# A hybrid recurrent layer on eight cores: border tokens' convolution once per head, sample convolution straight from PSUM

## The chip, the cores and the metric

The program runs on the 8 cores of one Trainium2 chip. Each core computes one prompt sequence of 2048 tokens and 16 sample sequences of 8 tokens (2176 tokens in all); the cores exchange nothing. The time is that of the slowest core, in device microseconds. The engines of a core are TensorE (PE in the rows; PEld is its weight load), VectorE (DVE), ScalarE (ACT), GpSimd (POOL) and SyncE (SP), which issues most DMAs.

## The reference

The layer normalises x, multiplies by w_in and runs two branches, RG-LRU and gated DeltaNet, whose outputs are merged and projected. What matters here is the causal convolution of width 4 in front of the DeltaNet branch's q, k and v:

```python
def causal_depthwise_conv(x, buf, w):
    T = x.shape[1]
    xp = jnp.concatenate([buf.astype(x.dtype), x], axis=1)
    y = sum(xp[:, i:i + T] * w[i].astype(x.dtype) for i in range(CONV_W))
    return y, xp[:, xp.shape[1] - (CONV_W - 1):]

qkv, gdn_conv_new = causal_depthwise_conv(gdn_qkv, gdn_conv_buf, gdn_conv_w)
qkv = jax.nn.silu(qkv).astype(jnp.float32)
```

For the prompt the buffer is zero; for the samples it is the last 3 rows of the old state. The last 3 inputs are an output (the new state). After it, q and k are l2-normalised, and the delta rule runs over chunks.

## The kernel before

Channels lie on the partitions and tokens along the free dimension. Prompt tokens come in segments of 512, so a head (128 channels each of q, k, v and gate) has four segments, s = 0 to 3. A software pipeline of 36 slots t goes over 32 prompt segments (8 heads times 4) and two sample units (t = 16 and 33, four heads each). Within a slot each engine runs a hand-written list of stages of several segments at once (t, t - 1, t - 2 ...) and of the LRU branch, three segments ahead. There is no scheduler: the order on each engine is that of the calls in pe_program, act_program, dve_program, pool_program and sp_program, and engines meet at semaphores.

In a slot TensorE makes the products z of segment t with the weights of k, q and v (pe_z0 and pe_z1, j = 1, 0, 2), those of the gate for segment t - 2, 128 columns zs of the sample tokens for one of q, k, v or gate (pe_zs; j = 1, 0, 2, 3 for s = 0, 1, 2, 3), and the two LRU products (pe_l0, pe_l1). All of these share two PSUM banks in turn (pe_z_take); a product waits for whatever releases the product before it in the same bank. Other banks: 2 for short uses one after another (m_rel), 3 for the doubling steps a and b, 4 and 5 for pairs (k0_rel, k1_rel), 6 and 7 for the state recurrence.

The convolution of a segment: ScalarE multiplies z by the last tap into the tile cv (act_tap), VectorE adds the taps 0, 1, 2 from PSUM (dve_conv, L1613). The first three tokens of a segment need the last three of the segment before: dve_conv copies these into zc (L1619), which also releases the bank; GpSimd computes their part fx in five small operations (pool_fx, L2033 to L2039), and VectorE makes the first three columns with it (L1609). Then ScalarE's silu gives kqP and vfP.

The sample convolution: ScalarE copies zs into zpS (act_scp, L1170), whose rows hold 3 old and 8 new tokens for each of 16 sequences; the next slots' VectorE calls dve_sc make the four taps from it into cvS (L1636, then three times L1639) and copy the new state into stgS (L1644). The four calls stand apart: the first at the end of slot t, the others in slot t + 1 between taps of the main convolution. ScalarE's silu of cvS follows in slot t + 1 (act_sils). For the gate (s = 3) there is no convolution, only a copy and a silu. Old states are put into zpS before the loop, in 24 copies (L1538).

What is around it in a slot: pool_sqk squares k, pe_ssk sums it, dve_rk makes nbr from it (L1655 to L1663), pool_gB (L2131) scales the decay by nbr, pe_pk multiplies k and q, dve_p0 (L1687) makes p0, pool_y1 (L2140) makes the first iterate y1, pe_nT transposes it, dve_nA (L1708) makes nA, and the steps a, r, b, e follow in the next slot. GpSimd also makes kd, li, lo (from the LRU's scan L1851 on VectorE), qt and lb between sqk and y1. The state recurrence is a chain of WS (TensorE), vn (VectorE, L1720), KV (TensorE), s32 (VectorE, L1732), s16 (ScalarE), four times a slot.

## Time and profile before

| | us |
|---|---|
| median of 3 runs | 1333.23 |
| lowest and highest run | 1333.11, 1382.45 |
| profiled execution | 1331.56 |
| its span (slowest core, core 3) | 1329.7 |
| spans of the 8 cores | 1318.5 to 1329.7 |
| busy: TensorE, VectorE, ScalarE, GpSimd | 1054.9, 876.3, 845.9, 759.1 |

The profile is of one execution on the slowest core. The slot loop runs from about 107 us to somewhat beyond 929 us; ahead of it stand the norm, old states and row transposes, behind it a tail of sample states and the merge. The granted clock of TensorE, its mean over the span, is 0.923 of full speed on that core. A row of the timeline gives the start from the span's start, the duration, and in brackets how long the engine sat idle before it and who ended that. Most slots are 22 to 29 us long. In the rows the tile ps is PSUM, s_ stands before each SBUF tile's name.

### The profile page before, as it was taken

What the parts mean: (1) busy time and instruction counts of PE and PEld (TensorE: products, weight loads), DVE (VectorE), ACT (ScalarE), POOL (GpSimd) and SP (SyncE); (2) the same over time, 40 slices, a digit from 0 to 9 for tenths busy, and PEclk for the clock granted to TensorE, in tenths of its full rate; (3) what the DMA queues carried; (4) which work ended last, traced back from release to release, by engine and by line L of the source; (5) the groups of instructions that cost most, each with busy time, mean ns of one, the idle gap of its engine ahead of it and who ended that gap; (6) DMA issues with size and microseconds to landing.
All of it is one profiled execution on the core that took longest, in us unless ns stands there. A gap on an engine that the chain in (4) does not pass through costs nothing.

```text
span 1329.7 us, 28629 instructions; the slowest of 8 cores (1318.5 to 1329.7 us)
## 1 busy us (share of the span) xinstructions
PE 1054.9 (79%) x7379; PEld 605.7 (46%) x7379; DVE 876.3 (66%) x1814; ACT 845.9 (64%) x1616; POOL 759.1 (57%) x945
## 2 busy tenths in 40 slices
...
GB/s 210 173 7 46 46 87 37 83 65 41 90 49 61 71 92 53 76 81 88 62 114 82 78 65 44 107 81 87 74 131 218 200 163 64 111 64 96 95 83 77
DMA packets 90187, 118.15 MB, mean 89 GB/s; under 512 B 8521, under 2 KB 62921, under 8 KB 88754
## 3 DMA queue, kind: packets, MB, share of 16 engines
...
## 4 chain that ended last, share of the span: by engine, by line
PE 46%; issue 16%; DVE 13%; ACT 11%; POOL 8%; DMA 4%; DVEq 1%; POOLq 1%; ACTq 0%; SPq 0%
PE ps L983 18%; PE ps L575 5%; PE ps L1003 4%; PE ps L582 4%; DVE s_cv L1613 4%; DVE s_rw L1714 2%; DMA s_xt<-xp 2%; PE ps L914 2%; PE ps L732 2%; PE ps L741 2%; ACT L1292 2%; ACT s_yT L1252 2%; DMA s_gx<-go_scratch 1%; ACT s_rs L1292 1%; ACT s_cv L1128 1%
## 5 line engine op out<-in xcount | busy, mean ns | idle before, releaser
L1613 DVE SCALAR_TENSOR_TENSOR s_cv<-ps,s_vecs,s_cv 128x509 f32<-128x509 f32 (+2 forms) x288 | 213.1, 740 | 19.9 <-ACT s_cv L1128 17.2
L575 PE MATMUL ps<-s_xn,s_gw 128*128 128x512 bf16 x512 | 143.6, 406 | 38.9 <-DVE s_zc L1619 22.4
L1714 DVE TENSOR_TENSOR s_rw<-ps,s_p2I 128x512 bf16<-128x512 f32 x196 | 134.1, 684 | 35.1 <-PE ps L732 34.4
L1252 ACT CAST s_yT<-ps 128x512 bf16<-128x512 f32 x192 | 111.8, 582 | 51.7 <-PE ps L741 51.1
L582 PE MATMUL ps<-s_xn,s_gw 128*128 128x512 bf16 x512 | 139.3, 397 | 1.8 <-ACT s_wT L1268 1.3
L983 PE MATMUL ps<-s_xn,s_mw 128*128 128x512 bf16 (+2 forms) x640 | 126.4, 351 | 12.7 <-DMA s_mw<-mw_scratch 12.7
L1901 DVE SCALAR_TENSOR_TENSOR s_ms<-s_ms,ps 128x512 f32<-128x512 f32 (+2 forms) x80 | 47.6, 607 | 133.1 <-PE ps L983 124.1
L2285 POOL TENSOR_TENSOR s_mgd<-s_ms 128x512 bf16<-128x512 f32 (+2 forms) x40 | 44.0, 1104 | 133.3 <-DVE s_ms L1901 133.3
L2296 POOL TENSOR_TENSOR s_yt<-s_yt,s_xr 128x1024 f32<-128x1024 f32 x17 | 40.0, 2355 | 113.2 <-DVE s_yt L1916 113.2
L732 PE MATMUL ps<-s_nA,s_yT 128*128 128x128 bf16 x768 | 75.7, 222 | 32.4 <-ACT s_yT L1252 29.5
L1442 ACT ACTIVATE s_ms<-ps 128x512 f32<-128x512 f32 (+2 forms) x80 | 40.2, 533 | 95.9 <-PE ps L983 95.7
L1916 DVE SCALAR_TENSOR_TENSOR s_yt<-s_yt,s_ssD,s_npb 128x1024 f32<-128x1024 f32 x17 | 22.6, 1328 | 112.6 <-ACT s_ssD L1072 112.6
L983 PEld LDWEIGHTS ps<-s_xn,s_mw 128*128 128x128 bf16 x640 | 63.1, 99 | 69.8 <-issue 16.6
L1128 ACT ACTIVATE s_cv<-ps,s_vecs 128x509 f32<-128x509 f32 (+1 forms) x96 | 65.8, 687 | 43.6 <-PE ps L582 43.2
L741 PE MATMUL ps<-s_yT,s_rw 128*128 128x128 bf16 x768 | 77.0, 225 | 11.2 <-DVE s_rw L1714 10.7
L732 PEld LDWEIGHTS ps<-s_nA,s_yT 128*128 128x128 bf16 x768 | 53.6, 99 | 70.2 <-issue 47.9
L609 PE MATMUL ps<-s_xn,s_lw 128*128 128x512 bf16 x256 | 69.8, 397 | 15.8 <-ACT s_lsg L1422 15.4
L575 PEld LDWEIGHTS ps<-s_xn,s_gw 128*128 128x128 bf16 x512 | 45.3, 102 | 81.3 <-issue 52.3
L1810 DVE SCALAR_TENSOR_TENSOR s_xc<-ps,s_vecs,s_xc 128x509 f32<-128x509 f32 (+2 forms) x96 | 71.3, 743 | 3.6
L1455 ACT COPY s_yt<-ps 128x512 f32<-128x512 f32 x34 | 19.8, 586 | 83.8 <-PE ps L1003 83.8
L2093 POOL TENSOR_TENSOR s_kg<-s_k,s_egc 128x512 bf16<-128x512 bf16 x34 | 35.6, 1048 | 61.4 <-ACT s_k L1236 61.4
L983 PE MATMUL ps<-s_lx,s_mw 128*128 128x512 bf16 (+2 forms) x320 | 66.9, 353 | 2.5 <-DMA s_gx<-go_scratch 2.5
...
## 6 DMA issues: line engine op xcount, KB each, us to landing
...
```

The lines of the kernel that those rows point to most:

```text
L575: e.matmul(self.bank(b), lhsT=self.gw[h % 2][j][:, k, :], rhs=self.xn[:, k, s * 512:s * 512 + 512], start=(k == 0), stop=False)
L582: ins = e.matmul(self.bank(self.z_bank[(j, q)]), lhsT=self.gw[h % 2][j][:, k, :], rhs=self.xn[:, k, s * 512:s * 512 + 512], start=False, s ...
L609: e.matmul(self.bank(b), lhsT=self.lw[g % 2][j][:, k, :], rhs=self.xn[:, k, s * 512:s * 512 + 512], start=(k == 0), stop=False)
L732: ins = e.matmul(self.bank(3)[:, c * 128:(c + 1) * 128], lhsT=y[:, c, :], rhs=nA[:, c, :], start=True, stop=True)
L741: ins = e.matmul(self.bank(3)[:, c * 128:(c + 1) * 128], lhsT=self.rw[0][:, c, :], rhs=y[:, c, :], start=True, stop=True)
L983: ins = e.matmul(self.bank(b)[:, 0:n], lhsT=self.mw[c][:, j, k, :], rhs=x, start=(k == 0), stop=(k == KC - 1))
L1003: ins = e.matmul(self.bank(b), lhsT=self.mgd[s % 2][:, k, o * 128:(o + 1) * 128], rhs=self.wout16[:, k, hf * 512:(hf + 1) * 512], start=(k ...
L1128: e.activation(out=self.cv[j][0][:, a:512], in_=self.bank(self.z_bank[(j, q)])[:, a:512], func=AF.Identity, scale=self.vecs[:, blk:blk + 1 ...
L1252: e.copy(out=self.pick(self.yT, self.yTS, q)[:], in_=self.bank(3).rearrange(G3, t=128)).then_inc(*self.y_ok.up((q, k)))
L1613: ins = e.scalar_tensor_tensor(out=out[:, sh:512], in0=z[:, 0:512 - sh], scalar=w, in1=out[:, sh:512], op0=ALU.mult, op1=ALU.add)
L1714: e.tensor_tensor(out=self.rw[0][:], in0=self.bank(3).rearrange(G3, t=128), in1=self.p2I[:].unsqueeze(1).broadcast_to([128, 4, 128]), op=A ...
L1810: ins = e.scalar_tensor_tensor(out=xc[:, sh:512], in0=z[:, 0:512 - sh], scalar=wc(i), in1=xc[:, sh:512], op0=ALU.mult, op1=ALU.add)
```

## The change

Border tokens. Once per head (in the slot of s = 0) TensorE computes z of the 6 tokens around each of the three inner segment borders again, for q, k and v (pe_zh: 24 matmuls of 18 columns into bank 2). VectorE copies them to the tile zh (dve_zh), and GpSimd computes the whole convolution of the first three tokens of segments 1 to 3 from them in seven operations (pool_fo). For s = 1 to 3 pool_fx only copies three columns into cv, in two calls (q and k at the top of the slot, v later); dve_conv starts at column 3 and has no three-column instruction and no copy to zc any more. The z bank is released by the last tap. The copy of the last three columns for the state output (s = 3) stays and moves ahead of the last tap.

Sample tokens. ScalarE multiplies zs by the last tap into cvS instead of copying it to zpS. VectorE then copies the new state from PSUM, adds the old states' part hoS, and adds the taps 2, 1, 0 from PSUM with 112, 96 and 80 columns: five instructions in one block behind dve_rk(t), in the same slot. So the bank of zs is held until the last of them (scv_ok). For the gate ScalarE's silu reads PSUM itself, and the bank is held until then (sils_ok). act_sils stands now behind silu(t, 0) of the same slot. The old states' part is made before the loop for all 24 blocks by GpSimd (pool_hoS: five operations on up to 1152 columns, from the tile oldz that three VectorE copies fill instead of 24); SyncE waits for it before the loop's first row DMAs. Some tiles change places in SBUF (edge, few, yt, xr).

```diff
@@ pe_z_take: what gives a z bank back
-        b, before = self.pe_z_take((j, q), (self.sil_ok[3] if j == 3 else self.zc_ok[j], q))
+        b, before = self.pe_z_take((j, q), (self.sil_ok[3] if j == 3 else self.cv_ok[j], q))
-        b, before = self.pe_z_take(("s", q), (self.scp_ok, q))
+        b, before = self.pe_z_take(("s", q), (self.sils_ok if j == 3 else self.scv_ok, q))
@@ TensorE, in the slot after pe_ls
+            self.pe_zh(e, t)
+        for j in range(3):
+            for k in range(KC):
+                x = self.xn[:, k, 509:2045].rearrange("p (b t) -> p b t", t=512)[:, :, 0:6]
+                ins = e.matmul(self.bank(2)[:, 18 * j:18 * j + 18], lhsT=self.gw[h % 2][j][:, k, :], rhs=x, start=(k == 0), stop=(k == KC - 1))
+        ins.then_inc(*self.ph_ok.up(h))
@@ ScalarE: the sample silu moves behind silu(t, 0); the sample copy
-            self.act_sils(e, t - 1)
             self.act_scp(e, t)
...
             self.act_silu(e, t, 0)
+            self.act_sils(e, t)
-        e.copy(out=self.zpS[:, 8 * j + h, :].rearrange("p (s t) -> p s t", t=11)[:, :, 3:11],
-               in_=self.bank(self.z_bank[("s", q)])[:, 0:128].rearrange("p (s t) -> p s t", t=8)).then_inc(*self.scp_ok.up(q))
+        e.activation(out=self.cvS[:], in_=self.bank(self.z_bank[("s", q)])[:, 0:128], func=AF.Identity, scale=self.vecs[:, w:w + 1]).then_inc(
+            *self.scp_ok.up(q))
@@ VectorE: the prompt's convolution
-            if s:
-                e.wait_ge(self.fx_ok.s, self.fx_ok[q])
-                w3 = V_GCW + 3 * 24 + 8 * j + h
-                t.of(e.scalar_tensor_tensor(out=out[:, 0:3], in0=z[:, 0:3], scalar=self.vecs[:, w3:w3 + 1], in1=self.fx[:, j, :],
-                                            op0=ALU.mult, op1=ALU.add))
+        if i == 2 and s == 3:
+            e.tensor_copy(out=self.stg_gc[:, 8 * j + h, :], in_=z[:, 509:512])
+        a = 3 if s else sh
+        ins = e.scalar_tensor_tensor(out=out[:, a:512], in0=z[:, a - sh:512 - sh], scalar=w, in1=out[:, a:512], op0=ALU.mult, op1=ALU.add)
-        dst = self.stg_gc[:, 8 * j + h, :] if s == 3 else self.zc[:, j, :]
-        e.tensor_copy(out=dst, in_=z[:, 509:512]).then_inc(*self.zc_ok[j].up(q))
+    def dve_zh(self, e, q):
+        e.tensor_copy(out=self.zh, in_=self.bank(2)[:, 0:54].rearrange("p (j i) -> p j i", i=18)).then_inc(*self.zh_ok.up(h))
@@ VectorE: the sample convolution, in one block after dve_rk(t)
+        e.wait_ge(self.scp_ok.s, self.scp_ok[q])
+        e.tensor_copy(out=self.stgS[:, row, :].rearrange("p (s i) -> p s i", i=3), in_=z[:, :, 5:8])
+        v = t.of(e.tensor_tensor(out=out[:, :, 0:3], in0=out[:, :, 0:3], in1=self.hoS[:, row, :].rearrange("p (s i) -> p s i", i=3), op=ALU.add))
+        for i in (2, 1, 0):
+            w = V_GCW + i * 24 + row
+            e.wait_ge(t.s, v)
+            ins = e.scalar_tensor_tensor(out=out[:, :, 3 - i:8], in0=z[:, :, 0:5 + i], scalar=self.vecs[:, w:w + 1], in1=out[:, :, 3 - i:8],
+                                         op0=ALU.mult, op1=ALU.add)
+            if i:
+                v = t.of(ins)
+        ins.then_inc(*self.scv_ok.up(q))
@@ GpSimd: pool_fx is two copies, pool_fo once per head (s = 0), pool_hoS once
+        v = t.of(e.tensor_tensor(out=f, in0=z(0), in1=w(0), op=ALU.mult))
+        for i in range(1, 4):
+            u = t.of(e.tensor_tensor(out=ft, in0=z(i), in1=w(i), op=ALU.mult))
+            e.wait_ge(t.s, max(u, v))
+            ins = e.tensor_tensor(out=f, in0=f, in1=ft, op=ALU.add)
+            if i < 3:
+                v = t.of(ins)
+                e.wait_ge(t.s, v)
+        ins.then_inc(*self.fo_ok.up(h))
...
+        e.tensor_copy(out=self.cv[:, j, 0:3], in_=self.fo[:, j, 3 * s - 3:3 * s]).then_inc(*self.fx_ok.up((q, v)))
```

VectorE, slot 13 (s = 1) around the three instructions that make nbr (in the changed kernel the tile few holds rr and nbr); before:

```order
L1613 SCALAR_TENSOR_TENSOR s_cv_0<-ps,s_vecs,s_cv_0 128x511 [waits dve_step]
L1619 COPY s_zc<-ps 128x3
L1720 TENSOR_SCALAR s_vn<-ps,s_nbr 128x128 [waits ws_ok]
L1714 TENSOR_TENSOR s_rw<-ps,s_p2I 128x512 [waits a_ok]
L1639 SCALAR_TENSOR_TENSOR s_cvS<-s_zpS,s_vecs,s_cvS 128x128 [waits dve_step]
L1644 COPY s_stgS<-s_zpS 128x48
L1732 SCALAR_TENSOR_TENSOR s_s_0<-s_s_0,s_eglb,ps 128x128 [waits kv_ok,s16_ok]
L1655 TENSOR_SCALAR s_t_0<-ps 128x4 [waits nk_ok,ssk_ok]
L1657 RECIPROCAL s_rr<-s_t_0 128x4 [waits t1_ok]
L1663 TENSOR_TENSOR s_nbr<-s_rr,s_nbeta 128x4 [waits gB_ok,dve_step]
L1851 SCALAR_TENSOR_TENSOR s_lh<-s_la,s_lh,s_lb 128x512 [waits lo_ok,lsc_ok,lb_ok]
```

and in the changed kernel:

```order
L1762 SCALAR_TENSOR_TENSOR s_s_0<-s_s_0,s_eglb,ps 128x128 [waits kv_ok,s16_ok]
L1637 SCALAR_TENSOR_TENSOR s_cv<-ps,s_vecs,s_cv 128x509 [waits dve_step] x2
L1750 TENSOR_SCALAR s_vn<-ps,s_few 128x128 [waits ws_ok]
L1744 TENSOR_TENSOR s_rw<-ps,s_p2I 128x512 [waits a_ok]
L1762 SCALAR_TENSOR_TENSOR s_s_0<-s_s_0,s_eglb,ps 128x128 [waits kv_ok,s16_ok]
L1685 TENSOR_SCALAR s_t_0<-ps 128x4 [waits nk_ok,ssk_ok]
L1687 RECIPROCAL s_few<-s_t_0 128x4 [waits t1_ok]
L1693 TENSOR_TENSOR s_few<-s_few,s_nbeta 128x4 [waits gB_ok,dve_step]
L1666 COPY s_stgS<-ps 128x48 [waits scp_ok]
L1667 TENSOR_TENSOR s_cvS<-s_cvS,s_hoS 128x16x3
L1671 SCALAR_TENSOR_TENSOR s_cvS<-ps,s_vecs,s_cvS 128x16x7 [waits dve_step]
L1671 SCALAR_TENSOR_TENSOR s_cvS<-ps,s_vecs,s_cvS 128x16x6 [waits dve_step]
L1671 SCALAR_TENSOR_TENSOR s_cvS<-ps,s_vecs,s_cvS 128x16x5 [waits dve_step]
```

The sample tap and copy ahead of nbr are gone, and the five instructions of the same slot's sample convolution stand behind nbr, ahead of the LRU scan.

TensorE, slot 13, from the sample product zs (128 columns) to z of v (weights gw_2, 512 columns), with the semaphores that each waits for; before:

```order
L596 MATMUL ps<-s_xn,s_gw_0 128x128 [waits zc_q_ok,d_gw1]
L596 MATMUL ps<-s_xn,s_gw_0 128x128 x7
L801 MATMUL ps<-s_vn,s_kd 128x128 [waits vn_ok]
L802 MATMUL ps<-s_aqk,s_vn 128x128
L609 MATMUL ps<-s_xn,s_lw_1 128x512 [waits silg_ok,d_lw1]
L609 MATMUL ps<-s_xn,s_lw_1 128x512 x3
L769 MATMUL ps<-s_v_0,s_yT 128x128 [waits s32_ok]
L741 MATMUL ps<-s_yT,s_rw 128x128 [waits r_ok]
L741 MATMUL ps<-s_yT,s_rw 128x128 x3
L575 MATMUL ps<-s_xn,s_gw_2 128x512 [waits scp_ok,d_gw1]
L575 MATMUL ps<-s_xn,s_gw_2 128x512 x3
```

and in the changed kernel:

```order
L615 MATMUL ps<-s_xn,s_gw_0 128x128 [waits cv_q_ok,d_gw1]
L615 MATMUL ps<-s_xn,s_gw_0 128x128 x7
L820 MATMUL ps<-s_vn,s_kd 128x128 [waits vn_ok]
L821 MATMUL ps<-s_aqk,s_vn 128x128
L628 MATMUL ps<-s_xn,s_lw_1 128x512 [waits silg_ok,d_lw1]
L628 MATMUL ps<-s_xn,s_lw_1 128x512 x3
L788 MATMUL ps<-s_v_0,s_yT 128x128 [waits s32_ok]
L760 MATMUL ps<-s_yT,s_rw 128x128 [waits r_ok]
L760 MATMUL ps<-s_yT,s_rw 128x128 x3
L579 MATMUL ps<-s_xn,s_gw_2 128x512 [waits scv_ok,d_gw1]
L579 MATMUL ps<-s_xn,s_gw_2 128x512 x3
```

The order is the same; zs waits for the last tap instead of the copy, and z of v for the sample convolution (scv_ok) instead of ScalarE's copy (scp_ok).

GpSimd, slot 12 (s = 0), from the square of k to kd, in the changed kernel (edge holds zh, fo and its scratch):

```order
L2128 TENSOR_TENSOR s_sqk<-s_kqP 128x512 [waits ssk_ok,silk_ok]
L2111 TENSOR_SCALAR s_fxl<-s_zcl,s_vecs 128x3 [waits lzc_ok]
L2112 TENSOR_SCALAR s_fxlt<-s_zcl,s_vecs 128x2
L2113 TENSOR_SCALAR s_fxlt<-s_zcl,s_vecs 128x1
L2115 TENSOR_TENSOR s_fxl<-s_fxl,s_fxlt 128x2 [waits pool_step]
L2117 TENSOR_TENSOR s_fxl<-s_fxl,s_fxlt 128x1 [waits pool_step]
L2084 TENSOR_TENSOR s_edge<-s_edge,s_vecs 128x3x9 [waits zh_ok]
L2086 TENSOR_TENSOR s_edge<-s_edge,s_vecs 128x3x9
L2088 TENSOR_TENSOR s_edge<-s_edge 128x3x9 [waits pool_step]
L2086 TENSOR_TENSOR s_edge<-s_edge,s_vecs 128x3x9 [waits pool_step]
L2088 TENSOR_TENSOR s_edge<-s_edge 128x3x9 [waits pool_step]
L2086 TENSOR_TENSOR s_edge<-s_edge,s_vecs 128x3x9 [waits pool_step]
L2088 TENSOR_TENSOR s_edge<-s_edge 128x3x9 [waits pool_step]
L2167 TENSOR_TENSOR s_kd<-s_k_0,s_kdc 128x512 [waits kv_ok,k16_ok]
```

The seven operations on edge are new; before, kd stood right behind the last operation on fxl.

## Rows read from the trace of the kernel before

**Rows 1.** Slot loop: length, busy us (count) PE PEld DVE ACT POOL, clock, DMA

```profile
107.00:929.00 822.00, 646.89 (x5123) 375.77 (x5123) 718.06 (x1515) 651.38 (x1265) 623.96 (x812) 0.96 0.42 71
```

**Rows 2.** Who waited for line L1619: us in total, times

```profile
  PE ps L575: 33.2, 29
  PE ps L596: 10.2, 22
```

**Rows 3.** Timeline, slot 13: start, duration (us), engine, line, operation, [idle before]

```profile
410.16 1.27 POOL L2218 TENSOR_TENSOR s_lb<-s_lb,s_lm 128x512 f32<-128x512 f32 x1 [0.97 <-ACT s_lm L1412]
...
410.80 0.78 DVE L1639 SCALAR_TENSOR_TENSOR s_cvS<-s_zpS,s_vecs,s_cvS 128x128 f32<-128x128 f32 x1
...
417.30 0.25 ACT L1170 COPY s_zpS<-ps 128x128 f32<-128x128 f32 x1
...
417.82 0.17 DVE L1663 TENSOR_TENSOR s_nbr<-s_rr,s_nbeta 128x4 f32<-128x4 f32 x1
...
417.88 1.02 PE L575 MATMUL ps<-s_xn,s_gw 128*128 128x512 bf16 x4
...
418.14 2.05 POOL L2131 TENSOR_TENSOR s_gB<-s_gI,s_nbr 128x512 f32<-128x512 f32 x1 [1.50 <-DVE s_nbr L1663]
```

**Rows 4.** VectorE groups by form: count, busy us, mean ns, idle before

```profile
L1639 DVE SCALAR_TENSOR_TENSOR s_cvS<-s_zpS,s_vecs,s_cvS 128x128 f32<-128x128 f32 x72 | 48.0, 667 | 0.0
...
L1732 DVE SCALAR_TENSOR_TENSOR s_s<-s_s,s_eglb,ps 128x128 f32<-128x128 f32 x120 | 41.1, 342 | 10.7 <-PE ps L802 9.9 <-issue 0.3
...
L1609 DVE SCALAR_TENSOR_TENSOR s_cv<-ps,s_vecs,s_fx 128x3 f32<-128x3 f32 x72 | 15.3, 213 | 0.3 <-issue 0.3
...
L1619 DVE COPY s_zc<-ps 128x3 f32<-128x3 f32 x72 | 10.7, 149 | 0.0
L1636 DVE TENSOR_SCALAR s_cvS<-s_zpS,s_vecs 128x128 f32<-128x128 f32 x24 | 9.9, 412 | 0.0
L1644 DVE COPY s_stgS<-s_zpS 128x48 f32<-128x48 f32 x24 | 9.3, 387 | 0.0
```

**Rows 5.** Timeline, before the loop and in slot 0

```profile
85.18 2.84 DVE L1538 COPY s_zpS<-ps 128x48 f32<-128x48 f32 x24
...
117.58 1.91 PE L575 MATMUL ps<-s_xn,s_gw 128*128 128x512 bf16 x4
...
117.88 0.27 ACT L1170 COPY s_zpS<-ps 128x128 f32<-128x128 f32 x1 [2.70 <-PE ps L596]
```

**Rows 6.** Timeline, slot 12 (a head starts)

```profile
391.53 1.60 DVE L1613 SCALAR_TENSOR_TENSOR s_cv<-ps,s_vecs,s_cv 128x510 f32<-128x510 f32 x2
...
395.15 0.48 DVE L1663 TENSOR_TENSOR s_nbr<-s_rr,s_nbeta 128x4 f32<-128x4 f32 x1
...
395.33 1.02 PE L575 MATMUL ps<-s_xn,s_gw 128*128 128x512 bf16 x4
```

**Rows 7.** Timeline, before the loop: eight matmuls of 16 columns

```profile
80.11 0.41 PE L500 MATMUL ps<-s_wba,s_xn 128*128 128x16 bf16 x8
```

**Rows 8.** Timeline, slot 13: first and last of the five start-column operations

```profile
405.99 0.20 POOL L2033 TENSOR_TENSOR s_fx<-s_zc,s_vecs 128x9 f32<-128x9 f32 x1
...
407.00 0.19 POOL L2039 TENSOR_TENSOR s_fx<-s_fx,s_fxt 128x3 f32<-128x3 f32 x1
```

**Rows 9.** Timeline, slot 10 (two rows), then slot 11

```profile
343.95 1.04 POOL L2064 TENSOR_TENSOR s_sqk<-s_kqP 128x512 bf16<-128x512 bf16 x1 [1.24 <-ACT s_kqP L1145]
...
356.80 0.64 POOL L2140 TENSOR_SCALAR_AFFINE_SELECT s_yT<-s_p 128x512 bf16<-128x512 bf16 x1
...
373.70 1.02 PE L575 MATMUL ps<-s_xn,s_gw 128*128 128x512 bf16 x4
...
378.50 0.68 DVE L1687 TENSOR_TENSOR s_p<-ps,s_gB 128x512 bf16<-128x512 f32 x1
...
380.03 0.64 POOL L2140 TENSOR_SCALAR_AFFINE_SELECT s_yT<-s_p 128x512 bf16<-128x512 bf16 x1
```

**Rows 10.** Instructions on the tile zpS: duration ns min/median/max, first and last start

```profile
L1636 DVE TENSOR_SCALAR s_cvS<-s_zpS,s_vecs x24: 275/278/1333, 127.5 to 885.1; 128x128 f32<-128x128 f32 x24
```

156 lines of the change are left out of this document (93 added, 63 removed).

## The prediction, made blind

> **What bounds the kernel now.** I read the page first, then the busy time of the loop, then the waits, then the timeline of four slots. VectorE is the densest engine: in the slot loop it is busy 718.06 of 822.00 us, ScalarE 651.38, TensorE 646.89, GpSimd 623.96 [rows 1]. None is full, so no engine bounds the loop alone: a slot is a ring of waits that goes through all four. Two of its links touch the change. First, TensorE waits for the small copy of the last three convolution columns (L1619), because that copy gives the PSUM bank back: 33.2 us in 29 waits of the z matmuls and 10.2 us in 22 waits of the sample matmuls [rows 2]. Second, the z products use only two banks in turn. In every slot the order is z(k), z(q), z(gate), zs, l1, z(v), l0, so z(v) takes the bank that zs used and waits for zs's release. Today that release is ScalarE's copy, and it is early: in slot 13 the copy ends at 417.55 and z(v) starts at 417.88, right behind TensorE's other work [rows 3].
>
> I number slots by t; a head starts at s = 0 (slots 0, 4, 8, 12, 17 ...), and each head has s = 0 to 3. The sample conv of q, k, v falls on s = 0, 1, 2; s = 3 is the gate, without conv.
>
> **VectorE's ledger.** Removed: 72 three-column starts (15.3 us), 72 copies into zc (10.7), 72 sample taps (48.0), 24 first taps (9.9), 24 copies into stgS (9.3) [rows 4] and 24 copies of old states (2.8) [rows 5]: 96 us. Added: 24 stgS copies from PSUM, at the 0.2 us of such a 128x48 copy [rows 5]: 4.8; 24 adds of 128x48 with both inputs in SBUF, never seen here: between 0.2 us (the same size, free) and 1.1 us (behind one whole GpSimd operation, as below), I take 0.5: 12; 72 taps of 112, 96 and 80 columns from PSUM, bounded by 0.21 us (three columns) and 0.342 (128 columns, L1732), I take 0.32: 23 [rows 4]; 8 copies zh: 1.6; 3 copies of 384 columns at about 0.5: 1.5. Sum 43, so VectorE loses 53 us of busy time.
>
> Little of that is on the path as it stands. Where a sample tap stood between two dependent taps of the main conv, it filled the gap that the semaphore between them needs: taps 2 and 3 of q in slot 12, without it, take 1.60 us; in slot 13 the tap beside GpSimd's 1.27 us operation lasts 0.78 us and costs about 0.5, an undisturbed one (0.34) costs about 0.06 [rows 3, 6]. So a removed tap is worth 0.06 to 1 us, not 0.667.
>
> The tap of slot 13 starts at 410.80 and ends at 411.58, while GpSimd's operation ran from 410.16 to 411.43 [rows 3]: VectorE with both inputs in SBUF stands until GpSimd is through. The Trainium skill, SBUF — State Buffer, section "SBUF: two separate sides", says that the port shared by the two is a lock held for the whole instruction, taken by the first to start; gB starts 0.15 us after nbr ends [rows 3]. By that rule it blocks the new add until gB ends, and each sample conv would last almost 1 us longer than by my sum.
>
> **What the new conv costs where it stands.** It is one block behind nbr: copy, add, three taps, each waiting for the one before. A dependent VectorE instruction starts about 0.1 us after the one before. So 0.1 + 0.3 + 0.1 + 0.33 + 0.1 + 0.31 + 0.1 + 0.29 = about 1.65 us, 2.5 if the add is blocked. Only then may z(v) start (for s = 3: after ScalarE's silu of q and the gate's silu). Behind z(v) on TensorE stand the value transposes, WS, z(v)'s second half, a5, KV, l1 and pk, so S's update, the scan's successors and p0 wait for them.
>
> s = 1 (slot 13). The removed work lets nbr end about 1.2 us before 417.99. But the conv also needs ScalarE's scaled copy, behind a ScalarE queue without idle time: it ends at about 417.35 (0.2 earlier, since the sample silu left its place). Conv 417.4 to 419.2, z(v) at 419.2 instead of 417.88: +1.3. GpSimd's chain and TensorE's idle time before nT take part of it; about +0.9 reaches the next slot. Times 8: +7.
>
> s = 0 (slot 12). Nothing is saved ahead of nbr, since the slot before was the gate's. nbr ends at 395.63; conv to about 397.3; z(v) 397.3 instead of 395.33: +2.0 [rows 6]. TensorE adds 24 matmuls of 18 columns. 8 matmuls of 16 columns take 0.41 us [rows 7], 24 then at most 1.2, I take 0.85; they push a3 and so r3 and vn by 0.2 to 0.5. GpSimd adds seven 27-element operations in a chain (pool_fo) ahead of kd, gB, lo, qt, lbx and y1. The old chain of five took from 405.99 to 407.19, 1.2 us [rows 8]; a dependent one follows the last after about 0.35, so seven take 2.1 us; 0.5 is absorbed. y1 comes 1.6 us later, and with it nT and nA. Both ways give +1.6. Slot 0 is apart; times 7: +11.
>
> s = 2 (slot 10). Here the path goes from sqk (343.95) to y1 (356.80) through GpSimd without a pause, weight DMAs included [rows 9]. What VectorE gains ahead of nbr (about 2.5 us) pays for the conv; z(v) moves by about 0.2. GpSimd gets one small copy more there: +0.15, times 8: +1.
>
> s = 3 (slot 11). VectorE gains about 2.5 us ahead of nbr and pays nothing; nbr goes to about 372.0, and GpSimd's chain is ahead by 1.3. But z(v) waits for silu(q) and the gate's silu on ScalarE and moves only from 373.70 by about -0.2, and p0 (378.50) with it, so y1 goes from 380.03 to 379.0 and nA is earlier by 0.4 [rows 9]. Times 8: -3.
>
> Start. Old-state copies: 3 instead of 24 (2.84 us, [rows 5]), 0.6 us of it on the path, as the gate's softplus ends soon after. pool_hoS (3456 elements in five operations, some 8 us at GpSimd's 1.27 us for 512 [rows 3]) lies under the row transposes and row DMAs, which leave it 10 us; without that cover it would cost its excess, up to 8. In slot 0 z(v) (117.58) waits for a conv that can't start before 118.15 [rows 5] and lasts 1.65: +2.3. Together +1.7.
>
> Late slots. The first sample tap stands on the path near the slot's start, and three times it is blocked for about 1 us (0.28 free, 1.33 at most [rows 10]): -3.
>
> Sum: 7 + 11 + 1 - 3 + 1.7 - 3 = about +15 us. The profiled execution took 1331.6 us (span 1329.7 and 1.9 around it), so 1346.6 for it, and 1348 against the median of 1333.2. I say 1347.
>
> **Rivals.** (A) VectorE is the real bound. For it: 87% of the loop, and 43 us of TensorE waits on L1619, which vanish (the bank comes back 0.15 us and the sample tap earlier). Against: ScalarE has no idle time from the table load to the sample copy, and z(v)'s wait is new. If half of the 53 us reach the end, 1306; all, 1280. It decides where TensorE's z(v) does not wait for the conv.
> (B) Gains and costs cancel: slots s = 2 and 3 pass on 1 us more than I give them (-16), so 1320 to 1338.
> (C) The bank wait goes through in full: each of 24 conv slots is longer by 1.65 us: +40, with slot 0 among them and no gain elsewhere, 1373. The lock of the skill's SBUF page is part of this case; with its 2.5 us, 24 slots would give +60, 1393.
> (D) The change does what it says but the zh and fo chains are hidden and only the bank wait counts: 1340; it lies in my own range.
>
> **How the numbers follow.** Forecast with D (1338 to 1360): 0.43. B: 0.27. A: 0.12, of which 0.09 is faster by over 2% (under 1306.6). C: 0.18, all but 0.01 of it slower by over 2% (over 1359.9), with 0.02 from the forecast's own edge: 0.19. Within 2%, about what a measurement of this kernel tells from no change: 0.72. The range leaves out 0.09 of A below and 0.1 of C above: 1310 to 1373.
>
> **What would show it.** Right: TensorE's z(v) line gets a wait for VectorE's last sample tap of 0.5 to 2 us in slots of s = 0 to 2, and for the sample silu in s = 3; waits on the zc copy are gone; VectorE's busy time in the loop falls by some 50 us, its idle time grows; slots of s = 0 are longer by 1 to 2.5 us; pool_fo lasts about 2.1 us. Wrong: z(v) starts without a wait, or the s = 0 slots get no longer, or the new add is never blocked and the front of a slot turns out to follow VectorE (then A or B); an add over 1 us everywhere gives C.

## The result, and the profile after

The changed kernel takes 1355.2 us (median), the kernel before 1333.17 in the same runs: 1.0172 times as long, with a 95% interval of 1.014 to 1.0204. The interval's upper end lies just beyond 2%. Its profiled execution has a span of 1353.5 us on the slowest core, against 1329.7. Some executions run in a slower state (one of the four here took 1429.23 us), and every ratio compares the others alone.

I measured both kernels by one mark in each slot, the start of nT (TensorE, L737 now, L718 before), and by the start of sqk (GpSimd, L2128, L2064). From sqk to nT is the second part of a slot, from there to the next sqk the first. The row of s = 0 also holds the sample unit of slot 16 (22.2 us before, 22.0 after).

| sums over the loop, us | before | after | difference | predicted |
|---|---|---|---|---|
| first sqk | 115.3 | 115.6 | +0.3 | +1.7 |
| slots of s = 0 | 197.2 | 216.9 | +19.7 | +11 |
| slots of s = 1 | 187.2 | 186.7 | -0.5 | +7 |
| slots of s = 2 | 208.2 | 210.2 | +2.0 | +1 |
| slots of s = 3 | 198.2 | 197.1 | -1.1 | -3 |
| first sqk to last nT | 790.8 | 810.9 | +20.1 | |
| behind the last nT | 423.5 | 427.0 | +3.5 | 0 |

(The late slots' -3 of the prediction has no line of its own. Of the +1.7 for the start, -0.6 was meant ahead of the first sqk and +2.3 for slot 0, which came out at +0.03. The time behind the last nT differs as much between the eight cores of one execution: 417.5 to 426.7 before, 420.0 to 427.1 after.)

Waits of TensorE's z matmuls after the change (us in total, times, longest). These answer to [rows 2]:

```profile
PE ps L579 <- DVE s_cvS L1671: 34.2, 21, 2.6
...
PE ps L579 <- DVE s_cv L1637: 15.6, 26, 1.0
...
PE ps L579 <- ACT s_sgS L1222: 11.4, 7, 1.6
```

The 33.2 us behind the copy of L1619 are gone. In their place z waits 34.2 us for the sample convolution and 11.4 for the gate's sample silu, and 15.6 for the last tap of the main convolution. The groups of the new instructions (count, busy, mean ns, idle before):

```profile
L1667 DVE TENSOR_TENSOR s_cvS<-s_cvS,s_hoS 128x48 f32<-128x48 f32 x24 | 8.1, 338 | 0.0
L1671 DVE SCALAR_TENSOR_TENSOR s_cvS<-ps,s_vecs,s_cvS 128x112 f32<-128x112 f32 x24 | 8.0, 334 | 2.5
```

The taps of 96 and 80 columns take 7.6 and 7.2 us, so the three sum to 22.8 us (23 predicted), the add to 8.1 (12).

A head's first slot, slot 12, after the change. The first edge operation starts at 399.64, the last at 401.76, and sqk and nT frame the part that matters:

```profile
397.10 1.04 POOL L2128 TENSOR_TENSOR s_sqk<-s_kqP 128x512 bf16<-128x512 bf16 x1 [1.28 <-ACT s_kqP L1166]
...
399.64 0.24 POOL L2084 TENSOR_TENSOR s_edge<-s_edge,s_vecs 128x27 f32<-128x27 f32 x1
...
400.44 0.20 DVE L1667 TENSOR_TENSOR s_cvS<-s_cvS,s_hoS 128x48 f32<-128x48 f32 x1
...
400.75 1.16 DVE L1671 SCALAR_TENSOR_TENSOR s_cvS<-ps,s_vecs,s_cvS 128x112 f32<-128x112 f32 x3
...
401.96 2.02 POOL L2167 TENSOR_TENSOR s_kd<-s_k,s_kdc 128x512 bf16<-128x512 bf16 x1
...
402.16 1.02 PE L579 MATMUL ps<-s_xn,s_gw 128*128 128x512 bf16 x4 [1.75 <-DVE s_cvS L1671]
...
410.52 0.38 PE L737 MATMUL ps<-s_idb,s_yT 128*128 128x128 bf16 x4 [0.53 <-POOL s_yT L2204]
```

And the same frame before (the rows between are [rows 6]):

```profile
392.00 1.04 POOL L2064 TENSOR_TENSOR s_sqk<-s_kqP 128x512 bf16<-128x512 bf16 x1 [1.28 <-ACT s_kqP L1145]
...
394.56 1.05 POOL L2103 TENSOR_TENSOR s_kd<-s_k,s_kdc 128x512 bf16<-128x512 bf16 x1
...
403.05 0.38 PE L718 MATMUL ps<-s_idb,s_yT 128*128 128x128 bf16 x4 [0.61 <-POOL s_yT L2140]
```

Before, kd starts 2.56 us behind sqk; now seven operations stand ahead of it, it starts 4.86 us behind, and gB, lo, qt, lbx and y1 follow without idle time. (kd lasts 2.02 us, beside VectorE's scan; before, gB stood beside the scan and lasted 1.94, so this us is paid in both.) nT starts 13.42 us behind sqk instead of 11.05, +2.37. From sqk to y1 each of the seven slots of s = 0 behind slot 0 grew by 2.28 to 2.38 us. z(v) waits for the sample convolution: 5.06 us behind sqk instead of 3.33, +1.73.

Slot 13 (s = 1) after, then before; z(v) of before is in [rows 3]:

```profile
421.48 1.04 POOL L2128 TENSOR_TENSOR s_sqk<-s_kqP 128x512 bf16<-128x512 bf16 x1 [1.28 <-ACT s_kqP L1166]
...
426.79 1.02 PE L579 MATMUL ps<-s_xn,s_gw 128*128 128x512 bf16 x4 [1.61 <-DVE s_cvS L1671]
...
433.84 0.33 PE L737 MATMUL ps<-s_idb,s_yT 128*128 128x128 bf16 x3 [1.76 <-ACT s_rs L1318]
```

```profile
413.94 1.04 POOL L2064 TENSOR_TENSOR s_sqk<-s_kqP 128x512 bf16<-128x512 bf16 x1 [1.24 <-ACT s_kqP L1145]
...
425.09 0.38 PE L718 MATMUL ps<-s_idb,s_yT 128*128 128x128 bf16 x4 [1.92 <-POOL s_yT L2140]
```

z(v) is 5.31 us behind sqk instead of 3.94 (+1.37), and nT 12.36 instead of 11.15 (+1.21), now released by ScalarE's rs, which is late because z(v) was. So an undisturbed slot of s = 1 did become longer by what the prediction said. But the other slots of s = 1 before were not undisturbed. In slot 9 of before a second sample tap, beside GpSimd's operation, lasted three times its time, and the slot was 1.1 us longer than slot 13:

```profile
322.24 0.98 DVE L1639 SCALAR_TENSOR_TENSOR s_cvS<-s_zpS,s_vecs,s_cvS 128x128 f32<-128x128 f32 x1
```

The loop as a whole, before and after (length, busy us of PE, PEld, DVE, ACT, POOL, granted clock, DMA), and one short stretch of after, slot 9 behind z(v):

```profile
115.33:906.16 790.83, 631.96 (x5001) 366.50 (x5002) 700.98 (x1483) 633.87 (x1232) 611.97 (x798) 0.97 0.42 71
```

```profile
115.65:926.52 810.87, 639.88 (x5169) 372.55 (x5170) 668.88 (x1348) 630.18 (x1225) 601.66 (x782) 0.96 0.38 69
332.50:335.80 3.30, 3.30 (x28) 1.94 (x26) 2.91 (x6) 2.12 (x4) 3.26 (x4) 1.00 0.39 53
```

VectorE is busy 668.9 us instead of 701.0 in a longer loop, which is 32 us less and not the forecast 53.

### The profile page after: what moved, and what is told of

Its sections match the earlier page's. It is cut to its first block, busy times and chain, and to the rows that moved or that the text cites. A ratio compares the mean times of both kernels' runs of the same rounds, so it can differ in the third digit from the quotient of the medians.

```text
span 1353.5 us, 28905 instructions; the slowest of 8 cores (1343.3 to 1353.5 us)
## 1 busy us (share of the span) xinstructions
PE 1067.9 (79%) x7571; PEld 615.5 (45%) x7571; DVE 844.8 (62%) x1657; ACT 842.1 (62%) x1608; POOL 757.8 (56%) x934
## 3 DMA queue, kind: packets, MB, share of 16 engines
q1 hardware_dynamic: 78002, 92.71, 26.5%
## 4 chain that ended last, share of the span: by engine, by line
PE 50%; issue 14%; DVE 12%; ACT 12%; POOL 7%; DMA 4%; DVEq 1%; ACTq 0%; POOLq 0%; SPq 0%
PE ps L1002 17%; PE ps L579 6%; PE ps L586 5%; PE ps L1022 4%; DVE s_cv L1637 3%; PE ps L751 2%; ACT L1318 2%; PE ps L933 2%; DMA s_xt<-xp 2%; ACT s_yT L1278 2%; PE ps L760 2%; DVE s_rw L1744 2%; DVE s_cvS L1671 1%; PE ps L635 1%; ACT s_rs L1318 1%
## 5 line engine op out<-in xcount | busy, mean ns | idle before, releaser
L1637 DVE SCALAR_TENSOR_TENSOR s_cv<-ps,s_vecs,s_cv 128x509 f32<-128x509 f32 (+2 forms) x288 | 213.4, 741 | 22.4 <-ACT s_cv L1147 16.1
L579 PE MATMUL ps<-s_xn,s_gw 128*128 128x512 bf16 x512 | 143.1, 405 | 66.6 <-DVE s_cvS L1671 34.2
L628 PE MATMUL ps<-s_xn,s_lw 128*128 128x512 bf16 x256 | 70.5, 401 | 18.6 <-ACT s_lsg L1448 18.5
L635 PE MATMUL ps<-s_xn,s_lw 128*128 128x512 bf16 x256 | 70.6, 401 | 0.0
```

Source lines behind the costliest of these rows:

```text
L579: e.matmul(self.bank(b), lhsT=self.gw[h % 2][j][:, k, :], rhs=self.xn[:, k, s * 512:s * 512 + 512], start=(k == 0), stop=False)
L628: e.matmul(self.bank(b), lhsT=self.lw[g % 2][j][:, k, :], rhs=self.xn[:, k, s * 512:s * 512 + 512], start=(k == 0), stop=False)
L635: ins = e.matmul(self.bank(self.z_bank[("l%d" % j, r)]), lhsT=self.lw[g % 2][j][:, k, :], rhs=self.xn[:, k, s * 512:s * 512 + 512], start= ...
L1637: ins = e.scalar_tensor_tensor(out=out[:, a:512], in0=z[:, a - sh:512 - sh], scalar=w, in1=out[:, a:512], op0=ALU.mult, op1=ALU.add)
```

## The experiments

Ratios are to the kernel before, with 95% intervals. "Half-clock time" is twice (1 - granted clock) times the length from first sqk to last nT, as a mean over the eight cores of the profiled execution; the two levels of the clock are 1.2 and 2.4 GHz. The profile of e7 is of an execution of 1340.92 us, in which cores 2 and 3 have 95 and 81 us at half clock and the other six 47 to 64; that of e10 is of one of 1372.38 us, whose excess lies behind the loop.

| kernel | us | ratio | loop, mean of cores | half-clock time |
|---|---|---|---|---|
| before | 1333.2 | 1 | 786.7 | 49 |
| after | 1355.2 | 1.0172 [1.014, 1.0204] | 810.4 | 64 |
| e1 border chain in the gap | 1352.85 | 1.0147 [1.0128, 1.0165] | 806.1 | 69 |
| e2 border part alone | 1355.55 | 1.0171 [1.0153, 1.019] | 810.2 | 88 |
| e3 sample part alone | 1357.45 | 1.0185 [1.0167, 1.0204] | 810.8 | 66 |
| e4 bank back at a copy | 1364.97 | 1.0243 [1.0226, 1.0259] | 818.9 | 82 |
| e5 e4, block behind the scan | 1400.38 | 1.0514 [1.0499, 1.053] | 854.5 | 132 |
| e6 e5 + e1 | 1413.69 | 1.0613 [1.0595, 1.0631] | 866.7 | 144 |
| e7 border part alone, chain in the gap | 1334.77 | 1.0015 [0.9997, 1.0033] | 788.7 | 65 |
| e8 bank held 1.2 us longer | 1400.36 | 1.0505 [1.0483, 1.0526] | 850.5 | 132 |
| e9 e8 + matmuls in the wait | 1378.97 | 1.0363 [1.0345, 1.0381] | 831.4 | 65 |
| e10 after + such matmuls | 1356.13 | 1.0191 [1.0171, 1.0211] | 810.6 | 57 |
| e11 e1 + such matmuls | 1347.68 | 1.0125 [1.0105, 1.0145] | 800.0 | 40 |
| e12 e7 + matmuls at the slot's end | 1341.0 | 1.0078 [1.0061, 1.0095] | 795.7 | 49 |

### e1: the border chain in GpSimd's idle time

```diff
-            self.pool_fx(e, t, 0)
+            if not self.first_cut(t):      # s == 1
+                self.pool_fx(e, t, 0)
...
             self.pool_dmsk(e, t)
+            if self.first_cut(t):
+                self.pool_fo(e, t - 1)
+                self.pool_fx(e, t, 0)
             self.pool_kg(e, t - 1)
...
-            self.pool_fo(e, t)
```

> The seven border operations (pool_fo) and the first copy behind them move from the second half of the slot of s = 0, where they stand ahead of kd, gB, lo, qt, lb and y1, into GpSimd's idle time ahead of kg in the next slot (2.6 us there, the chain takes 2.36). Theory 1: the chain of seven is the cost, since from sqk to y1 GpSimd has no idle time in a slot of s = 0; that stretch goes from 12.6 back to 10.25 us in 7 slots, 7 x 2.36 = 16.5 us less than the changed kernel, 1339. Theory 2 (the prediction's): the bank wait of z(v) gives the same delay by itself, so only about 0.4 us a slot comes back, 1352.

Measured: 1352.85. The timeline of slots 12 and 13 in e1:

```profile
403.02 1.04 POOL L2134 TENSOR_TENSOR s_sqk<-s_kqP 128x512 bf16<-128x512 bf16 x1 [1.28 <-ACT s_kqP L1166]
...
408.80 1.02 PE L579 MATMUL ps<-s_xn,s_gw 128*128 128x512 bf16 x4 [2.46 <-DVE s_cvS L1671]
...
415.85 0.38 PE L737 MATMUL ps<-s_idb,s_yT 128*128 128x128 bf16 x4 [0.43 <-ACT s_rs L1318]
...
418.57 0.23 POOL L2090 TENSOR_TENSOR s_edge<-s_edge,s_vecs 128x27 f32<-128x27 f32 x1
```

The chain now runs from 418.57 in the next slot and kg follows at 421.22, so the move did what it should. nT is 12.83 us behind sqk in slot 12. It was 13.42 with the chain in front, and 11.05 in the kernel before. So only 0.6 us came back in the slots 4, 8 and 12: with the chain gone, z(v)'s wait gives almost the same delay. That is the prediction's picture of two causes side by side (theory 2), with one thing it lacks. The wait is longer than in the changed kernel (2.46 us for 1.75), because GpSimd's kd and li now run beside nbr (0.52 us for 0.17) and the add (0.59 for 0.20); z(v) starts 0.72 us later. Over the slots of s = 0 the sum falls by 8.7 us, but the slots of s = 1 and 2 take 2.7 and 5.4 more. Of this, slots 6 and 10 have 1.0 us each behind z(v): there the clock is at 0.52 and 0.51 for 3.3 us behind a wait of 2.64 us, where the changed kernel, behind waits of 2.62, has 1.00.

### e2 and e3: each part alone

```diff
@@ e2: sample tokens as before
-        b, before = self.pe_z_take(("s", q), (self.sils_ok if j == 3 else self.scv_ok, q))
+        b, before = self.pe_z_take(("s", q), (self.scp_ok, q))
...
@@ e3: border tokens as before
-            self.pe_zh(e, t)
-            self.dve_zh(e, t)
-            self.pool_fo(e, t)
+            self.pool_fx(e, t)
```

> The kernel before with the border tokens' part alone; the sample convolution is the old one with its copy to zpS. Theory 1: the chain of seven costs 16.5 us and the removed small VectorE instructions give back a few, 1345 (1333 + 12). Theory 2 (bank wait and chain cost the same, once): also about 1333 + 11 - 3 = 1341 in the slots of s = 0, with the other slots shorter. Theory 3, the bank wait is what costs: 1335 or less.

> The kernel before with the sample part alone (five instructions in a block behind nbr, the bank held until the last tap); the border columns are made the old way. Theory 1: z(v) waits 1.7 us for the conv in every slot, but the path through GpSimd (sqk to y1) doesn't feel it, so 1333 + 3 = 1336. Theory 2: the wait is passed on in the slots of s = 0 and 1: 1333 + 15 = 1348. Theory 3: the freed VectorE time wins: below 1330.

Measured: 1355.55 and 1357.45. Each part alone costs as much as both, which none of the expectations had. In e2 the loop is 22 us longer than before on the slowest core, all of it in the slots of s = 0 (+22.4); s = 1 gains 4.9 and s = 2 loses 4.8. In e3 s = 0 costs 10.5 (1.5 a slot, near the 1.6 that was forecast for the bank wait), s = 1 8.8, s = 2 6.0, and s = 3 gains 4.5. Together the two causes in s = 0 overlap. In s = 1 the border part alone gains and the sample part alone costs more than both together (-0.5); that the small instructions taken away pay for the bank wait there is likely, but not shown.

### e4, e5 and e6: give the bank back early

```diff
@@ e4: ScalarE
-        e.activation(out=self.cvS[:], in_=self.bank(self.z_bank[("s", q)])[:, 0:128], func=AF.Identity, scale=self.vecs[:, w:w + 1]).then_inc(
+        e.copy(out=self.zsS[:], in_=self.bank(self.z_bank[("s", q)])[:, 0:128]).then_inc(*self.scp_ok.up(q))
@@ e4: VectorE, z is zsS now
+        v = t.of(e.tensor_scalar(out=out, in0=z, scalar1=self.vecs[:, w:w + 1], scalar2=None, op0=ALU.mult))
@@ e5, e6: also
-            self.dve_sc(e, t)
             self.dve_snew(e, t - 4, 1)
             self.dve_lsc(e, lru(t - 2))
+            self.dve_sc(e, t)
```

> The changed kernel, but ScalarE copies zs to SBUF (one instruction as before) and VectorE makes all four taps from there, one 128-column instruction more; so the bank is free at the copy and z(v) waits for no conv. Theory 1: the wait of 1.7 us is mostly slack, about 1355 - 3 = 1352, with z(v) 1.7 us earlier in the slot. Theory 2: the wait is half of the loss: 1355 - 10 = 1345. Theory 3 (the extra SBUF instructions of VectorE meet GpSimd's): 1355 or more.

> Kernel e4 (bank given back by ScalarE's copy) with the sample block of VectorE moved behind the LRU scan. In e4 GpSimd's lo waited for a scan that was 0.97 us later than in the changed kernel, because the sample block stands ahead of it and its add lasts 0.86 us beside gB. Theory 1: a slot pays for that scan and for the bank, and not for VectorE's busy time; slots of s = 1 go from 23.3 us (changed kernel, slots 5, 9, 13) to about 22, those of s = 0 keep GpSimd's chain: 1355 - 10 = 1345, 20 less than e4. Theory 2: the longer VectorE block itself (2.5 us) costs, wherever it stands: 1360 or more.

> e5 with the border chain in GpSimd's idle time (e1's edit). Theory 1: nothing of the change is then on the path: neither chain, nor bank, nor a late scan; slots of s = 0 return to about 22.2 us: 1345 - 16 = 1329, at or under the kernel before. Theory 2: TensorE's clock falls more often, as in e1 (81 us of loop at half the granted clock on the slowest core against 64), and eats half of it: 1340.

Measured: 1364.97, 1400.38, 1413.69, all against my theory 1. e4 came out as its theory 3 said (1355 or more) and e5 as its theory 2 (1360 or more), both by the longer block on VectorE; e6 is slower than both of its theories. Slot 9 of e4:

```profile
330.96 1.02 PE L579 MATMUL ps<-s_xn,s_gw 128*128 128x512 bf16 x4
...
331.08 1.07 POOL L2193 TENSOR_TENSOR s_gB<-s_gI,s_few 128x512 f32<-128x512 f32 x1 [0.78 <-DVE s_few L1691]
...
331.35 0.86 DVE L1665 TENSOR_TENSOR s_cvS<-s_cvS,s_hoS 128x48 f32<-128x48 f32 x1
...
334.96 1.28 POOL L2312 TENSOR_TENSOR s_lo<-s_lh,s_lsg 128x512 bf16<-128x512 f32 x1 [2.82 <-DVE s_lh L1879]
```

z(v) starts 1.8 us earlier in the slot, with no wait. But the add, both inputs in SBUF, lasts 0.86 us beside gB (0.20 in slot 9 of the changed kernel, where it starts 0.04 us ahead of gB), the scan behind the block is late by 0.97, and GpSimd's lo sits idle for it: y1 comes 0.84 later. e4 says that VectorE's block is on the path through the scan. e5, which takes the scan out of its way, is worse. Its slot 9:

```profile
339.85 2.05 POOL L2193 TENSOR_TENSOR s_gB<-s_gI,s_few 128x512 f32<-128x512 f32 x1 [0.79 <-DVE s_few L1691]
...
340.98 0.96 DVE L1661 COPY s_stgS<-s_zsS 128x48 f32<-128x48 f32 x1
...
341.86 1.34 DVE L1663 TENSOR_SCALAR s_cvS<-s_zsS,s_vecs 128x128 f32<-128x128 f32 x1
341.86 1.25 POOL L2312 TENSOR_TENSOR s_lo<-s_lh,s_lsg 128x512 bf16<-128x512 f32 x1
...
344.87 0.31 ACT L1217 ACTIVATE s_kqS<-s_cvS 128x128 bf16<-128x128 f32 x1 [3.89 <-DVE s_cvS L1669]
```

The scan starts at 339.77, now just ahead of gB, and gB lasts 2.05 us for 1.07 in e4. Behind the scan the block meets the rest of gB and then lo: the 48-column copy lasts 0.96 us, until gB ends, and the 128-column product 1.34 beside lo. ScalarE, whose silu of the sample tokens stands ahead of its tap of v and all behind it, sits idle 3.89 us for it, and TensorE 3.02 for the vn that stands behind the block. e6 shows the same from the other side. It is 13 us slower than e5, and its slots of s = 0 are 15 us longer: in e5 the border chain held gB and lo back, so that in slots 4 and 12 the copy and the product took 0.16 and 0.28 us; with the chain gone they take 0.95 and 1.34 there too. So taking the data from SBUF changed which wait there is, not whether there is one. The failure of e5 is shown; that the bank wait by itself is cheap or dear can't be read from these three, because the block grew with it.

### e7: the border part without its chain

```diff
@@ e2 with the edit of e1
```

> e2 (border part alone, old sample convolution) with the border chain in GpSimd's idle time ahead of kg. Theory 1 (the chain in the slots of s = 0 is the cost of the border part): 1355.5 - 16.5 = 1339, and lower, near 1333, if the stretches at half clock that e2 has on top (98 us against 55) come from the stalls that the chain makes. Theory 2 (the clock's stretches have nothing to do with the chain): 1348.

Measured: 1334.77, the kernel before within the interval [0.9997, 1.0033]. Slot 12:

```profile
397.56 1.04 POOL L2115 TENSOR_TENSOR s_sqk<-s_kqP 128x512 bf16<-128x512 bf16 x1 [1.28 <-ACT s_kqP L1165]
...
408.61 0.38 PE L736 MATMUL ps<-s_idb,s_yT 128*128 128x128 bf16 x4 [0.52 <-POOL s_yT L2191]
```

nT is 11.05 us behind sqk, to the hundredth the kernel before. This is the lower branch of theory 1 (near 1333). The order of seven operations on GpSimd is therefore the whole cost of the border part: 1355.55 - 1334.77 = 21 us, of which 7 x 2.37 = 17 is the chain and the rest goes with 23 us less at half clock. Nor does the border part gain anything, although VectorE is relieved of 144 small instructions. That speaks against a bound by VectorE, though e7 has 16 us more at half clock than the kernel before, which may hide a gain of some us.

### e8 and e9: a longer wait, then the same wait with work in it

```diff
@@ e8: the bank of zs is given back by the scan behind the block
+        r = lru(q - 2)
+        held = (self.lsc_ok, r) if unit(r) else (self.scv_ok, q)
-        b, before = self.pe_z_take(("s", q), (self.sils_ok if j == 3 else self.scv_ok, q))
+        b, before = self.pe_z_take(("s", q), (self.sils_ok, q) if j == 3 else held)
@@ e9: e8, and ahead of z(v) eight matmuls into bank 2, read by nobody
+        e.wait_ge(self.t1_ok.s, self.t1_ok[q])
+        for k in range(8):
+            e.matmul(self.bank(2), lhsT=self.gw[h % 2][0][:, k, :], rhs=self.xn[:, k, 0:512], start=True, stop=True)
```

> The changed kernel, but the bank of zs is given back by the LRU scan that follows the sample block (about 1.4 us later); no instruction is added or moved. Theory 1: z(v)'s start is on the path in the slots of s = 1, whose W stretch waits for ScalarE, and hidden for 0.7 us behind the chain in those of s = 0: +1.3 x 8 and +0.6 x 7, 1355 + 15 = 1370. Theory 2: the wait is slack: 1355 to 1358.

> e8 (the bank given back by the scan) with eight 512-column matmuls of unused results put on TensorE ahead of z(v), into bank 2, which is free there; they run inside the 2.97 us that z(v) waits. In e8 the granted clock falls to 1.2 GHz behind that wait (132 us of the loop, mean of the cores, against 64 in the changed kernel). Theory 1: the idle time of TensorE brings the clock down, and that, not the bank wait by itself, makes 45 us out of 1.2 us more wait a slot: with work in the gap the half-clock time falls to about 70 us and the time to about 1375, although TensorE does more. Theory 2: the delayed z(v) itself is the loss: 1400 or more.

Measured: 1400.36 and 1378.97. e8 missed both of its theories (1370, or 1355 to 1358). Slot 9 of the changed kernel (sqk, z(v), nT):

```profile
326.05 1.04 POOL L2128 TENSOR_TENSOR s_sqk<-s_kqP 128x512 bf16<-128x512 bf16 x1 [1.28 <-ACT s_kqP L1166]
...
331.28 1.02 PE L579 MATMUL ps<-s_xn,s_gw 128*128 128x512 bf16 x4 [1.74 <-DVE s_cvS L1671]
...
338.29 0.38 PE L737 MATMUL ps<-s_idb,s_yT 128*128 128x128 bf16 x4 [0.54 <-ACT s_rs L1318]
```

Slot 9 of e8, in the timeline, then the loop and the stretch behind z(v) (busy times of PE, PEld, DVE, ACT and POOL, then the clock):

```profile
338.45 1.04 POOL L2130 TENSOR_TENSOR s_sqk<-s_kqP 128x512 bf16<-128x512 bf16 x1 [1.29 <-ACT s_kqP L1168]
...
344.90 1.02 PE L579 MATMUL ps<-s_xn,s_gw 128*128 128x512 bf16 x4 [2.97 <-DVE s_lh L1883]
...
346.59 1.49 PE L586 MATMUL ps<-s_xn,s_gw 128*128 128x512 bf16 x3 [0.22 <-issue]
...
353.58 0.38 PE L739 MATMUL ps<-s_idb,s_yT 128*128 128x128 bf16 x4 [0.53 <-ACT s_rs L1320]
```

```profile
116.82:973.41 856.59, 663.18 (x5074) 386.85 (x5169) 668.63 (x1348) 630.98 (x1225) 603.42 (x782) 0.92 0.34 65
346.10:349.40 3.30, 3.08 (x15) 1.65 (x15) 1.73 (x4) 1.22 (x2) 1.15 (x3) 0.50 0.64 91
```

z(v) starts 6.45 us behind sqk instead of 5.23 in the changed kernel, +1.22. Before it TensorE did nothing for 2.97 us; from about 346.1 on it gets 0.50 of its clock (1.2 GHz) for 3.3 us, and three matmuls of the second half of z(v) take 1.49 us, where four took 1.02 before. In the changed kernel the same stretch, behind a wait of 1.74 us, ran at 1.00 (the short stretch of after, above). nT comes 15.13 us behind sqk in e8, 12.24 in the changed kernel: +2.89. The same in e9:

```profile
338.17 1.04 POOL L2139 TENSOR_TENSOR s_sqk<-s_kqP 128x512 bf16<-128x512 bf16 x1 [1.27 <-ACT s_kqP L1177]
...
341.62 1.89 PE L612 MATMUL ps<-s_xn,s_gw 128*128 128x512 bf16 x8
...
344.63 1.02 PE L580 MATMUL ps<-s_xn,s_gw 128*128 128x512 bf16 x4 [1.13 <-DVE s_lh L1892]
...
351.64 0.38 PE L748 MATMUL ps<-s_idb,s_yT 128*128 128x128 bf16 x4 [0.45 <-ACT s_rs L1329]
```

```profile
116.49:953.17 836.68, 698.06 (x5424) 397.07 (x5425) 670.42 (x1348) 631.33 (x1225) 602.79 (x782) 0.96 0.33 67
345.80:349.10 3.30, 3.30 (x29) 1.91 (x27) 2.86 (x6) 2.07 (x4) 2.42 (x4) 1.00 0.63 102
```

The start of z(v) is e8's (6.46 us behind sqk), the clock stays at 1.00, and nT is 13.47 behind sqk. So of the 2.89 us, 1.23 are the wait, passed on in full, and 1.66 the clock. Over the loop the half-clock time goes from 132 to 65 us and the time falls by 21 us with more work on TensorE. The expectation for e9 was 1375.

In a slot of s = 0 e8 shows something else. Slot 8 of e8, and the stretch that stands as far behind z(v) as the one above:

```profile
313.96 1.04 POOL L2130 TENSOR_TENSOR s_sqk<-s_kqP 128x512 bf16<-128x512 bf16 x1 [1.27 <-ACT s_kqP L1168]
...
320.25 1.02 PE L579 MATMUL ps<-s_xn,s_gw 128*128 128x512 bf16 x4 [2.96 <-DVE s_lh L1883]
...
327.38 0.38 PE L739 MATMUL ps<-s_idb,s_yT 128*128 128x128 bf16 x4 [0.62 <-POOL s_yT L2206]
```

```profile
321.45:324.75 3.30, 3.25 (x27) 1.95 (x26) 2.90 (x6) 2.10 (x4) 3.28 (x4) 1.00 0.06 20
```

z(v) waits just as long and starts 6.29 us behind sqk instead of 5.06, but the clock stays at 1.00 and nT is 13.42 behind sqk, as in the changed kernel: GpSimd's chain hides 1.2 us more of the bank wait whole. So the wait is passed on in a slot of s = 1 and not in one of s = 0, and the length of this one wait does not decide whether the clock falls (2.96 us here, 2.97 in slot 9).

### e10, e11 and e12: such matmuls elsewhere

```diff
@@ e10, e11 (e1's edit too): four matmuls ahead of z(v); e12: e7 and four ahead of pe_sso
+            self.pe_fill(e, t, 4)
```

> The changed kernel with four such matmuls (0.85 us) ahead of z(v). Theory 1: its half-clock time (64 us against 49 before, mean of the cores) goes back to about 50, worth 0.47 us of loop per us at half clock: 1355 - 7 = 1348. Theory 2: its waits of 1.7 us are short enough and the half-clock stretches come from elsewhere: 1355.

> e1 (border chain in GpSimd's idle time) with the four matmuls ahead of z(v). Left is the bank wait alone, with TensorE's clock kept: 1353 - 8 = 1345 if the clock is what e1 lost on top (69 us at half clock); 1353 if not.

> e7 (border part with its chain in GpSimd's idle time, old sample convolution) with four matmuls (0.85 us) in TensorE's idle time ahead of the sums of squares (pe_sso), near the end of the slot. e7's half-clock time is 65 us against 49 before. If the filler keeps the clock: 1335 - 7 = 1328, faster than both kernels; if it delays nT or the sums by what it lasts: 1335 + 10 = 1345.

Measured: 1356.13, 1347.68, 1341.0. In the changed kernel itself the filler brings nothing (theory 2), with 7 us less at half clock: the clock is at most a small part of its loss. In e1 it brings 5 us (29 us less at half clock), nearer to the 1345 of its expectation than to 1353. In e12 it costs 6: the half-clock time is again that of before, but the filler delays what stands behind it (sqk to nT in slots 5, 9 and 13 is 0.4 to 0.6 us longer than in e7). No version is faster than the kernel before; e7 equals it.

## Why the prediction was right, and where its steps were not

The forecast was 1347, range 1310 to 1373, with "within 2%" likeliest; 1355.2 lies in the range, 8 us above the point, and its ratio of 1.0172 within 2%. That the sum came so near is in part luck: the slots of s = 0 cost 8.7 us more than forecast and those of s = 1 7.5 less.

- **The bank wait**: z(v)'s delay was forecast +1.3 (s = 1), +2.0 (s = 0), +0.2 (s = 2) and -0.2 (s = 3), and is +1.37, +1.73, +0.74 and -0.11 in slots 13, 12, 10 and 11. Right but for s = 2. There nbr (0.68 us) and the add were both stretched beside GpSimd's operations (slot 10 of the changed kernel; in slot 12 the add takes 0.20):

```profile
353.09 0.58 DVE L1667 TENSOR_TENSOR s_cvS<-s_cvS,s_hoS 128x48 f32<-128x48 f32 x1
...
355.19 1.02 PE L579 MATMUL ps<-s_xn,s_gw 128*128 128x512 bf16 x4 [2.62 <-DVE s_cvS L1671]
```

It waits 2.62 us, and hides as the prediction said, since GpSimd's chain of DMA issues is longer: sqk to y1 is 12.85 us before and 12.89 after.
- **s = 0, +1.6 a slot**: the step that failed by size. The chain was timed well (2.1 forecast; 399.64 to 402.0 is 2.35), but "0.5 is absorbed" was wrong: kd follows at once, and nothing is absorbed. From sqk to y1 it is +2.4 a slot in place of 1.6, and 2.8 with the first parts. That both causes give about the same was right, and e1 and e3 show it: without the chain 0.6 us comes back in slot 12, and the sample part alone costs 1.5 a slot.
- **s = 1, +0.9 times 8 = +7**: right for the slot that it was read from (+1.2), wrong in the multiplication. The sum is -0.5. Slots 5 and 9 of before were 1.4 and 1.1 us longer than slot 13 (a stretch at half clock, a blocked tap), and after the change the three are alike (23.2, 23.2 and 23.3 us). Slot 26 of before has sample taps of 1.23 and 1.44 us and became 2.0 us shorter (26.5 to 24.5). The taps from PSUM took at most 0.34 us in any slot, so the change takes such losses away. e3, where the small border instructions stay, has +8.8; its slots 1 and 9 run at half clock behind z(v).
- **s = 3, -3**: -1.1. In slot 11 y1 is earlier by 0.9 (10.58 behind sqk for 11.47), but nT then waits for ScalarE's rs and gives 0.7 of it back.
- **The start, +1.7**: +0.3. pool_hoS (8.8 us in five operations, 8 forecast) is hidden as said. z(v) of slot 0 does not wait for the conv: there is no LRU product between zs and z(v) in that slot, so z(v) gets the other bank. It starts at 117.94, ahead of the first sample tap (119.16). The same holds for slots 14, 31 and 32. That was in the code to be read.
- **VectorE's ledger**: by durations the entries are right but for the add (8.1 us for 12); with the measured ones they come to 55 us net, and the durations in the loop sum to 740 us for 797. The busy time falls by 32. In the records an instruction begins before its neighbour ends (e5's product starts at 341.86, its copy ends at 341.94), so a small instruction taken out gives back less than its duration.
- **Rivals**: A (VectorE is the bound) fell: the changed kernel has 32 us less on VectorE and is slower, and e7 takes 144 VectorE instructions out for nothing. B had gains that cancel, but they came in s = 1. C, the wait passed on in full, is what e9 shows for a slot of s = 1 beyond what the changed kernel has; in s = 0 e8 shows it hidden. D had it the wrong way round: the border chain is not the hidden part. The add of the changed kernel was blocked less than forecast: in 16 of its 24 slots it took 0.20 us, in slot 9 with a start 0.04 us ahead of gB. An operation of VectorE with both inputs in SBUF and one of GpSimd that reads SBUF exclude each other for the whole instruction, and the first to start goes first (the Trainium skill, "SBUF — State Buffer", section "SBUF: two separate sides"). e4 agrees: its add starts 0.27 us behind gB, takes 0.86 us and ends 0.06 us behind it.
- **Missed altogether**: the clock. I priced every wait at its length.

The chain is shown by e2 against e7. e3 shows what the sample part costs as a whole; e8 and e9 show how more of the bank wait is passed on. What the wait alone costs in e3, without the five instructions in one block, no run shows, as e4 made the block longer. How the +20 of the changed kernel divides between the parts is not one sum, since each alone would cost over 20. Why e1 and e2 have more half-clock time than the changed kernel stays open. So does the +3.5 us behind the loop, which may be chance (a mean of 2.0 over the cores).
